# Moving one column group's mean, one high half and its dependents within the pooling stage of a decoder trunk

## What was changed

`stats(3, 1)` goes from behind `window_tile(7)` to between `map_tile(9)` and `window_tile(8)`. On ScalarE the high half of `B21`'s first column group goes behind `scale_map(7)`, and `rsqrt(3, 1)` behind `scale_map(9)`. On VectorE the low half of `B21` goes behind the window sums of tile 6, and the two `normed(3, 1, ...)` behind those of tile 8. No instruction is added or taken away.

```diff
@@ TensorE
+                if i == 9:
+                    stats(3, 1)
                 window_tile(i - 1)
                 if i == 5:
                     stats(3, 0)
-                if i == 8:
-                    stats(3, 1)
             window_tile(9)
@@ ScalarE
                 if i == 6:
                     plain_left_hi(UNITS, A12)
                     first_right_hi(B11, UNITS, 0)
-                    first_right_hi(B21, UNITS, 0)
                     squares_and_scales(1, 0, 4, {2: 0, 3: 1})
                 if i == 7:
+                    first_right_hi(B21, UNITS, 0)
                     squares_and_scales(1, 4, 8, {4: 2, 5: 3, 6: 4, 7: 5})
                     scale_chunk(3, 1, 6)
                     scale_chunk(3, 1, 7)
                     plain_left_hi(UNITS, "A21")
                 if i == 8:
-                    rsqrt(3, 1)
                     squares_and_scales(2, 0, 3, {})
                 if i == 9:
+                    rsqrt(3, 1)
                     plain_left_hi(UNITS, A22)
                     squares_and_scales(2, 3, 8, {})
                     first_right_hi(B11, UNITS, 1)
@@ VectorE
                     first_right_lo(B11, UNITS, 0)
+                if i == 6:
                     first_right_lo(B21, UNITS, 0)
-                if i == 6:
                     plain_left_lo(UNITS, "A21")
+                if i == 8:
                     normed(3, 1, 0)
-                if i == 7:
                     normed(3, 1, 1)
-                if i == 8:
                     plain_left_lo(UNITS, A22)
```

## The program it belongs to

```python
h = rmsnorm(x, norm_mix[1])
# pool_mix: four channel groups of 256, trailing windows 2/4/8/16, per-group linear map
dlt = (pooled - h).reshape(B, T, 4, 256)
y = jnp.einsum('btgc,gce->btge', dlt, w_pool).reshape(B, T, D)
x = x + y * scale
x = x + jnp.square(jax.nn.relu(rmsnorm(x, norm_mlp[1]) @ w_up[1])) @ w_down[1]
# rmsnorm: x * rsqrt(mean(x*x) + 1e-6) * g
```

## Where the time went without the edit

| what | value |
|---|---|
| profiled execution's own time | 1805.87 us |
| its span in the profile | 1804.1 us |
| TensorE matmul (PE) busy | 1786.8 us, 99% |
| VectorE (DVE) busy | 1249.1 us, 69% |
| ScalarE (ACT) busy | 716.4 us, 40% |
| GpSimd (POOL) busy | 96.5 us, 5% |
| chain that ended last, PE's share | 93% |
| PE's waits between 1070 and 1200 us, all | 2.3 us in 5 waits |
| granted TensorE clock | full speed in all 40 slices |

### Its profile

One profiled execution on the slowest core, in us unless ns is written; L12 is line 12 of the kernel. 1 busy time (PEld: TensorE's weight loads), 2 busy tenths in 40 slices (PEclk: granted clock), 3 DMA queues, 4 the chain that ended last, 5 costly groups with the idle time before them and its releaser, 6 DMA issues.

```text
span 1804.1 us, 33419 instructions
## 1 busy us (share of the span) xinstructions
PE 1786.8 (99%) x13885; PEld 1747.2 (97%) x13885; DVE 1249.1 (69%) x1852; ACT 716.4 (40%) x1215; POOL 96.5 (5%) x127
## 2 busy tenths in 40 slices
PE   7999999999999999999999999999999999999999
PEld 6998888999999999999999999999999999999999
DVE  6357775467766666878686784767666687868674
ACT  6333343155433333524243347743333352424331
POOL 1200000140000000000000133200000000000000
PEclk9999999999999999999999999999999999999999
DMA  6310112322444335754435212243443474444522
GB/s 213 103 48 24 36 36 62 93 84 90 145 154 143 133 139 172 258 182 169 151 136 184 82 58 81 67 150 137 150 162 132 161 270 160 163 147 163 167 96 97
DMA packets 138679, 234.44 MB, mean 130 GB/s; under 512 B 6832, under 2 KB 85088, under 8 KB 134784
## 3 DMA queue, kind: packets, MB, share of 16 engines
q1 hardware_dynamic: 135040, 222.99, 35.8%
q0 software_dynamic: 3200, 9.21, 1.8%
q10 hardware_dynamic: 288, 0.09, 0.0%
HBM read 161.07 MB, written 71.47 MB: 129 GB/s over the span
## 4 chain that ended last, share of the span: by engine, by line
PE 93%; ACT 2%; DVE 2%; issue 1%; DMA 1%; POOL 0%; ACTq 0%; SPq 0%; DVEq 0%; POOLq 0%
PE out L874 19%; PE out L876 19%; PE out L875 19%; PE scores L876 5%; PE scores L875 5%; PE scores L874 5%; PE turned L876 5%; PE turned L875 5%; PE turned L874 5%; PE turned L1057 1%; PE scores L1005 1%; PE turned L1039 1%; PE out L1333 1%; DMA wide<-in_w_up 1%; ACT b_hi L1754 0%
## 5 line engine op out<-in xcount | busy, mean ns | idle before, releaser
L874 PE MATMUL out<-b_hi,ring 128*128 128x268 f32 (+1 forms) x2048 | 584.2, 285 | 0.9 <-ACT keep_a L1641 0.8
L876 PE MATMUL out<-b_hi,ring 128*128 128x268 f32 (+1 forms) x2048 | 585.0, 286 | 0.0
L875 PE MATMUL out<-b_lo,ring 128*128 128x268 f32 (+1 forms) x2048 | 584.6, 285 | 0.0
L1590 ACT ACTIVATE ring<-wide 128x512 fp32r<-128x512 f32 x360 | 218.5, 626 | 534.2 <-DVE wide L2292 216.5
L874 PEld LDWEIGHTS out<-b_hi,ring 128*128 128x128 f32 x2048 | 385.8, 188 | 1.6 <-DVE ring L2303 1.5
L876 PEld LDWEIGHTS out<-b_hi,ring 128*128 128x128 f32 x2048 | 385.3, 188 | 0.0
L875 PEld LDWEIGHTS out<-b_lo,ring 128*128 128x128 f32 x2048 | 385.2, 188 | 0.0
L2303 DVE TENSOR_TENSOR ring<-wide,ring 128x512 fp32r<-128x512 f32 x360 | 245.3, 689 | 129.2 <-ACT ring L1590 128.3
L874 PE MATMUL out<-act_hi,w_hi 128*128 128x352 f32 (+2 forms) x656 | 219.7, 335 | 9.0 <-DVE act_lo L2011 7.9
L875 PE MATMUL scores<-b_lo,ring 128*128 128x268 f32 (+1 forms) x784 | 223.8, 285 | 0.0
L875 PE MATMUL turned<-b_lo,ring 128*128 128x268 f32 (+1 forms) x784 | 223.8, 285 | 0.0
(11 more groups left out here) (221 smaller groups left out, 2597.3 us busy)
## 6 DMA issues: line engine op xcount, KB each, us to landing
wide<-in_w_up SPq DMA_DIRECT2D x32, 1024.0 KB, 6.0
wide<-in_w_down SPq DMA_DIRECT2D x32, 1024.0 KB, 5.2
b_full<-h_dram SPq DMA_DIRECT2D x28, 1072.0 KB, 5.0
b_full<-h_dram SPq DMA_DIRECT2D x28, 1056.0 KB, 5.2
h_dram<-hid SPq DMA_DIRECT2D x64, 268.0 KB, 2.1
h_dram<-hid SPq DMA_DIRECT2D x64, 264.0 KB, 2.1
h_dram<-hid SPq DMA_DIRECT2D x16, 804.0 KB, 3.7
h_dram<-hid SPq DMA_DIRECT2D x16, 792.0 KB, 3.7
```

Of the source, the lines that this page charges most:

```text
L874: nc.tensor.matmul(out, lhs[0], rhs[0], start=first, stop=False, skip_group_check=skip)
L875: nc.tensor.matmul(out, lhs[0], rhs[1], start=False, stop=False, skip_group_check=skip)
L876: return nc.tensor.matmul(out, lhs[1], rhs[0], start=False, stop=last, skip_group_check=skip)
L1590: nc.scalar.activation(cells(ring, n, 0), left_source(U, q), ACT.Copy).then_inc(left_hi, 1)
```

## Forecast, written ahead of the run

TensorE was taken to bound the kernel, so only its idle time could be won. A gain of 0.4 us, 0.6 us for the mean and about 0.2 us returned summed to near zero: 1805.7 us, range 1804.6 to 1806.9.

## On the chip

The kernel needs nearly the same time, 0.15% more.

The kernel after the change took 1808.78 us, the median of 22 runs (1807.52 to 1810.65), against 1806.05 us for the kernel before beside it (22 runs, 1805.5 to 1806.78): 2.73 us longer, ratio 1.0015 with a 95% interval of 1.0008 to 1.0021. That is under the 0.2% of the forecast's middle class, but outside the range of 1804.6 to 1806.9 us and clearly slower. The profiled execution took 1808.12 us, with a span of 1806.3 us against 1804.1 before.

The account below looks back on a forecast made before the run.

Parts of the forecast that it names:

- the forecast's middle class: Whole kernel: time within 0.2% of the kernel before, chance 0.95; faster by more had 0.02, slower by more 0.03.
- Only TensorE's own idle time can be won, at most 1.55 us: TensorE's idle time: 0.65 us ahead of the ninth map plus 0.90 ahead of the mean, 0.09% of the time.
- The wait of 0.65 us ahead of the ninth map goes, since ScalarE comes 0.5 us sooner: TensorE's wait for ScalarE's copies of the eighth map: one high half leaves their way, which should win the 0.65 us.
- one low half instead of two: VectorE's 3.47 us stretch: with only one low half left there, GpSimd's wait of 1.08 us may shrink too.
- The ninth map's copies come at about 1127.5 to 1128: First copy of the ninth map, freeing the tenth map's bank: expected then, behind the moved half; TensorE idles up to 2 us.
- the way to the other side: B21's low half slows GpSimd's adds, ninth map's copies 1.5 us later, plus 0.6 us for the mean: about 1808 us.
- the sum: Early 0.65 us mostly waited away, 0.4 remain at the tenth map, 0.6 come on, about 0.2 return: near zero.
- The mean, some 0.6 us, is paid behind the map: TensorE's mean, before in the shadow of the wait ahead of the tenth map, now costs some 0.6 us behind it.
- up to 2 us of idleness: TensorE ahead of the tenth map: idles up to 2 us, waiting for the bank the ninth map's first copy frees.

## Looking back

### Why the prediction was wrong

The main cause of the outcome: the change put both halves of B21 among ScalarE's squares and GpSimd's adds of them, ahead of ScalarE's copies of the ninth map. ScalarE's high half (1.24 us) made GpSimd wait 1.59 us for a square where it had waited 0.17. VectorE's low half (1.46 us) then ran beside the add, which took 1.72 us instead of 0.86. Against these stood 1.01 us less at the second add, beside which the low half had run before. The three add up to 1.27 us, and ScalarE's copies came at 1129.18 us instead of 1127.91. TensorE idled 2.76 us ahead of the tenth map. In that stretch its clock fell to 1.2 GHz, and half of the map ran slow. The kernel took 2.73 us longer, 1808.78 against 1806.05 us. With the B21 halves alone moved the kernel took 1807.76 us; with the mean alone moved 1806.08; with the idle stretch filled by useless matmuls 1806.93; and with VectorE's low halves of both B11 and B21 moved out of the adds' way and all else of the change kept 1805.11. That last kernel also takes away a slow add that the kernel before had, so it doesn't price the low half of B21 by itself.

- **"Only TensorE's own idle time can be won, at most 1.55 us": not contradicted.** The best variant, with both low halves late, ended 0.82 us under the kernel before, and the interval doesn't settle that it gained at all. A ceiling on the gain says nothing of the loss, and the range was drawn almost symmetrically about zero.
- **"The wait of 0.65 us ahead of the ninth map goes, since ScalarE comes 0.5 us sooner": wrong.** ScalarE came sooner by that much, but the next square needed GpSimd's first add, and this ended at 1120.79 us, with 1120.77 before. The remaining low half of B11 (1118.63 to 1120.08 us) set the end of the add, and it hadn't moved. The forecast hoped that one low half instead of two would shorten GpSimd's wait; the first one alone decides. With both low halves late the same add took 0.87 us and the wait of 0.65 us was gone.
- **"The ninth map's copies come at about 1127.5 to 1128": wrong, and this is the step that failed.** They came at 1129.18 us. The forecast knew the mechanism, since it named the collision with GpSimd's adds as the way to the other side and priced it at about 1808 us, but it left it out of the sum. It also put the moved high half ahead of this copy without counting that GpSimd waits for the square behind it (1.42 us longer, measured). The moved low half could only run behind the moved high half, and did at 1123.97 to 1125.43 us, where GpSimd's fourth add was due (0.86 us longer). Both could have been read before the run: in the trace of the kernel before, two adds take 1.64 and 1.86 us beside VectorE's pair of low halves and the other five of the group 0.85 to 0.87. Each follows the one before at 0.17 us, while ScalarE waits for them by 0.20 us at a time: a high half of 1.2 us among the squares had to show.
- **"The mean, some 0.6 us, is paid behind the map": the size was right and the net was smaller.** It took 0.53 us there. The window matmuls behind it took 3.72 us instead of 4.05, a gain of 0.33 where the forecast had 0.2. So with the mean alone moved the stretch was 0.03 us shorter in the profile and the median 0.15 us longer, inside its interval.
- **The clock was not thought of.** The forecast allowed up to 2 us of idleness and priced it as idleness only. In the profile after, the granted clock went from 1.00 to 0.50 while TensorE idled, and the map took 4.25 us, against 2.93 with the idle stretch filled: 1.32 us. From the start of tile 6's windows to the first product of the MLP the kernel took 1.19 us longer than before with the stretch filled, and 2.51 us longer with it idle. So in these profiles about half of the loss is late copies and half is clock; on the medians it is 1.00 and 1.73 us. The Trainium skill, "TensorE: Matmul & The Clock Gate", section "HAM oscillation — how this bites in real kernels", says that gaps in TensorE's work let the gate throttle it to half speed and that the work behind the gap pays for it. The trace agrees: 0.50 from 1130 to 1132 us, behind a gap of 2.76 us. The gaps of that section are longer, waits of some 3 to 5 us; here 2.76 us was enough.

On the collision, the Trainium skill, "SBUF — State Buffer", section "Who interferes with whom", says that a VectorE instruction with two inputs in SBUF and a GpSimd instruction that reads SBUF exclude each other, and that the later one to issue is blocked until the first ends. The traces agree. In the kernel after, the add issued 0.02 us behind the start of a low half of 1.45 us took 2.14, the one issued 0.46 us behind took 1.72, and both ended 0.7 us after the low half, a little less than the 0.85 us of an add alone.

What stays open is why the clock costs 1.7 us on the medians and 1.3 us in the one profile. Of the 22 runs after the change, two have a mean clock of 0.998 and took 1809.54 and 1810.65 us, so in some runs the loss is longer; where it lies in these no profile shows.

### What to carry to other kernels

Before moving an instruction into a chain in which two engines wait for each other in turn, look whether that chain has idle time where it will stand: here GpSimd's adds followed each other at 0.17 us, and ScalarE's 1.24 us among the squares left GpSimd idle for 1.59. Before moving a two-input VectorE instruction, look at what GpSimd is doing at its new time, and take the price from an add in the same trace that already met one: it ends when VectorE's instruction ends, plus most of its own time. A wait of TensorE isn't worth only its own length: one of 2 to 3 us also puts its clock at risk (7 of 11 and 17 of 22 runs below full clock here), and small work such as a mean is better left inside it than behind it. Where a mechanism can be named and its price read from rows, put it into the sum, not into the sentence on the other side.

### What the runs showed that was not expected

- An idle stretch under 3 us can cost clock, and does not in every run. With a longest gap of 2.76 us (whole change) 17 of 22 runs had a mean granted clock below 1.000, with 2.15 us (B21 halves alone) 7 of 11, with 1.55 us (both low halves late) 3 of 11, with 1.53 us (mean alone) 1 of 11, and with 0.90 us (before) none of 33. The gaps are those of one profile each, and only the profile of the whole change shows a fall; where the clock fell in the other runs was not seen, and the counts at 1.5 us are small. The loss shows as spread too: 1807.52 to 1810.65 us with the gap, 1806.71 to 1807.49 with it filled.
- Five matmuls that nothing reads, 2.34 us of TensorE's time, made the kernel 1.73 us faster than the whole change without them.
